# Four norm boundaries on 512 tokens, worked in two groups of 256 tokens

## The edit

`HALVED` names four boundaries: into the even mixer (`mix`), into the second feed-forward of layer 0 (`ffn2`), into the first of layer 1 (`ffn1`) and into the odd mixer (`odd`). There the last units of the stage before and the first pair of the stage behind are multiplied by two groups of 256 tokens, and the chain of the norm runs once for each group. The four modulation units that TensorE multiplied at `ffn1` stand beside the up products of the following feed-forward.

```diff
-MOD_BESIDE = {("ffn1", 0): ((0, 8, 5), (0, 18, 5)), ("ffn2", 0): ((1, 4, 5), (1, 14, 5)), ("ffn1", 1): ((1, 28, 4), None)}
-MOD_AT_NORM = {"mix": (0, 28, 4, 3, 4), "ffn2": (0, 32, 8, 5, 6), "ffn1": (1, 24, 4, 3, 4)}
+MOD_BESIDE = {("ffn1", 0): ((0, 8, 5), (0, 18, 5)), ("ffn2", 0): ((1, 4, 5), (1, 14, 5)), ("ffn1", 1): ((1, 24, 5), (1, 34, 1))}
+MOD_AT_NORM = {"mix": (0, 28, 4, 3, 4), "ffn2": (0, 32, 8, 5, 6)}
+HALVED = ('mix', 'ffn2', 'ffn1', 'odd')
+ROWS_FIRST = {"mix": 3, "ffn2": 5}
```

TensorE at the end of the stage before (`out_tail` does the same with the blocks of its last unit), and in the first pair of the stage behind, where `second` is `half_sum(1)` and `rows` the rest of the modulation rows:

```diff
+                def unit(added):
+                    part(0, 0)
+                    part(1, 0)
+                    part(0, 1)
+                    half_sum(0, added)
+                    part(1, 1, lambda: half_spread(0))
+                    c.units += 2
+                return tail_of(name, unit)
...
+                unit(0, 0)
+                second()
+                rows()
+                unit(1, 0, lambda: half_spread(1))
+                unit(0, 1)
+                unit(1, 1)
```

The sums, and what VectorE does in the norm:

```diff
+            def half_sum(p, added):
+
+                pe.wait_ge(S("sq_added"), added)
+                pe.wait_ge(S("root_ready"), c.of["norm"])
+                for t in range(NT * p, NT * p + NT):
+                    m = nc.tensor.matmul(ps[:, 4, t:t + 1], ss[:, t * P:(t + 1) * P], K("ones")[:, 0:1],
+                                         start=True, stop=True)
+                m.then_inc(S("ss_mm"), 1)
...
+                def pieces(p, among={}):
+                    dve.wait_ge(S("rstd_mm"), c.of["norm"] + 1)
+                    c.add(norm=1)
+                    for k in range(DC + 2):
+                        if k < DC:
+                            product(k, p)
+                        if k >= 2:
+                            low(k - 2, p)
+                        if k in among:
+                            among[k]()
+                def add_second():
+                    if name == "ffn2":
+                        add(0, 1)
+                    add(1, 1)
+                    squares(0, 1)
+                if name != "ffn2":
+                    dve_split(dve, 0, 0, c.units, (0,))
+                    add(0, 1)
+                reciprocal(0)
+                if name != "ffn2":
+                    dve_split(dve, 0, 0, c.units, (1,))
+                pieces(0, {2: add_second, 4: lambda: squares(1, 1)})
+                if at_norm:
+                    norm_mods_copy(at_norm)
+                if name == "odd":
+                    return lambda: reciprocal(1), lambda: pieces(1)
+                dve_split(dve, 0, 1, c.units + 1, (0,))
+                reciprocal(1)
+                dve_split(dve, 0, 1, c.units + 1, (1,))
+                pieces(1)
```

More of the change, by code:

```diff
@@ L1057, in ss_sum, with half_spread @@
                     norm_rows(at_norm, *MOD_AT_NORM[at_norm][3:])
+            def half_sum(p, added):
[5 more added lines that the diff above has]
+                m.then_inc(S("ss_mm"), 1)
+            def half_spread(p):
+                pe.wait_ge(S("rstd_col"), c.of["norm"] + 1)
+                for t in range(NT * p, NT * p + NT):
+                    m = nc.tensor.matmul(ps[:, 5, t * P:(t + 1) * P], rstd_col[:, t:t + 1].to_broadcast([P, P]), ident,
+                                         start=True, stop=True)
+                m.then_inc(S("rstd_mm"), 1)
+                c.add(norm=1)
@@ new lines, in tail_of, with down_tail, part @@
+            def tail_of(name, unit):
+                added = c.of["blocks"] + DC + CREDIT
+                c.add(blocks=DC + 2)
+                unit(added)
+                if name in MOD_AT_NORM:
+                    norm_rows(name, 0, ROWS_FIRST[name])
+                second = lambda: half_sum(1, added + 2)
+                rows = lambda: name in MOD_AT_NORM and norm_rows(name, ROWS_FIRST[name], MOD_AT_NORM[name][2])
+                return second, rows
+            def down_tail(name, half):
+                def part(s, p, among=None):
+                    cols = slice(p * T, (p + 1) * T)
+                    if p == 0:
+                        pe_banks_free(pe, c, 0, s)
+                    for h in range(2):
+                        if p == 0:
+                            pe_half_ready(pe, c, 0, s, h)
+                        w_h, w_l = half_of(c.units + s, s, h, half // 2, P)
+                        for j in range(half // 2):
+                            k = h * (half // 2) + j
+                            m = three(ps[:, 2 * s + p, 0:T], w_h[:, j, :], w_l[:, j, :], hid_h[:, k, cols], hid_l[:, k, cols],
+                                      k == 0, k == half - 1)
+                        if p:
+                            m.then_inc(S("mm_done"), 1)
+                        if among and h == 0:
+                            among()
+                    if p == 0:
+                        m.then_inc(S("half_mm"), 1)
+                def unit(added):
[6 more added lines that the diff above has]
+                return tail_of(name, unit)
@@ new lines, in out_tail, with part, unit @@
+            def out_tail(name):
+                def part(p, b, h):
+                    to = ps[:, 7, b * T:(b + 1) * T] if p else ps[:, 2 + b, 0:T]
+                    cols = slice(p * T, (p + 1) * T)
+                    w_h, w_l = half_of(c.units + 1, 1, h, DC // 2, 256)
+                    for j in range(DC // 2):
+                        k = h * (DC // 2) + j
+                        m = three(to, w_h[:, j, b * P:(b + 1) * P], w_l[:, j, b * P:(b + 1) * P], xh[:, k, cols], xl[:, k, cols], k == 0, k == DC - 1)
+                    return m
+                def unit(added):
+                    pe_blocks(pe, c, 0, 0, DC, 2 * T, xh, xl, 2, 256)
+                    pe_banks_free(pe, c, 0, 1)
+                    for h in range(2):
+                        pe_half_ready(pe, c, 0, 1, h)
+                    for b in range(2):
+                        for h in range(2):
+                            m = part(0, b, h)
+                        m.then_inc(S("half_mm"), 1)
+                    part(1, 0, 0)
+                    part(1, 0, 1)
+                    half_sum(0, added)
+                    part(1, 1, 0).then_inc(S("mm_done"), 1)
+                    half_spread(0)
+                    part(1, 1, 1).then_inc(S("mm_done"), 1)
+                    c.units += 2
+                return tail_of(name, unit)
@@ new lines, in pair_by_halves, with unit @@
+            def pair_by_halves(ready, second, rows, parts_of):
+                base = c.of["norm_hi"] - 2 * DC
+                def unit(s, p, among=None):
+                    cols = slice(p * T, (p + 1) * T)
+                    if p == 0:
+                        pe_banks_free(pe, c, 0, s)
+                    for k in range(DC):
+                        if p == 0:
+                            ready(s, k)
+                        if s == 0:
+                            pe.wait_ge(S("norm_lo"), base + p * DC + k + 1)
+                        for b in range(2):
+                            w_h, w_l = parts_of(s, b, k)
+                            m = three(ps[:, 2 * s + b, cols], w_h, w_l, xh[:, k, cols], xl[:, k, cols], k == 0, k == DC - 1)
+                        if among and k == DC // 2 - 1:
+                            among()
+                        if p and k % 4 == 3 and ready is by_chunks:
+                            m.then_inc(S("mm_done"), 1)
+                    if p and ready is not by_chunks:
+                        m.then_inc(S("mm_done"), 2)
+                unit(0, 0)
[4 more added lines that the diff above has]
+                unit(1, 1)
@@ new lines, in by_chunks, with by_blocks, chunk_weights, block_weights @@
+            def by_chunks(s, k):
+                if k % 4 == 0:
+                    pe_half_ready(pe, c, 0, s, k // 4)
+            def by_blocks(s, k):
+                if k == 0:
+                    for g in range(2):
+                        pe_half_ready(pe, c, 0, s, g)
+            def chunk_weights(s, b, k):
+                w_h, w_l = half_of(c.units + s, s, k // 4, DC // 2, 256)
+                return w_h[:, k % 4, b * P:(b + 1) * P], w_l[:, k % 4, b * P:(b + 1) * P]
+            def block_weights(s, b, k):
+                w_h, w_l = half_of(c.units + s, s, b, DC, P)
+                return w_h[:, k, :], w_l[:, k, :]
@@ L1165, in ffn, with even @@
                         pairs_of(pe, c, pairs, up, first=p0 == 0, before=rows_before, unroll=bool(part))
-                    pairs_of(pe, c, 4, down, first=True, before=rest)
+                    by_tail = n == 1 and tail in HALVED
+                    pairs_of(pe, c, 4 - by_tail, down, first=True, before=rest)
                     c.hidden += half
                 if opened == OPENING:
-                    pe.wait_ge(S("bcast_ready"), 1)
+                    pe.wait_ge(S("small_ready"), 2)
+                if by_tail:
+                    return down_tail(tail, half)
                 ss_sum(n_tok // P, 1, at_norm, 2 if n_tok == T else 4)
-            def even():
+            def even(by_halves):
```

(163 more changed lines are left out.)

155 lines of the change are left out of this document (108 added, 47 removed).

## The computation

```python
def _prenorm(h, gain, shift, scale):
    return _rmsnorm(h, gain) * (1.0 + scale) + shift

for layer in range(DEPTH):
    last = layer == DEPTH - 1
    sh1, sc1, g1, shm, scm, gm, sh2, sc2, g2 = _modulation(c, ada_w[layer], ada_b[layer])
    csh1, csc1, cg1, cshm, cscm, cgm, csh2, csc2, cg2 = _modulation(c_ctx, ada_w[layer], ada_b[layer])
    h = h + 0.5 * g1 * _swiglu(_prenorm(h, norm_ffn1[layer], sh1, sc1), ffn1_w_in[layer], ffn1_w_out[layer])
    hc = hc + 0.5 * cg1 * _swiglu(_prenorm(hc, norm_ffn1[layer], csh1, csc1), ffn1_w_in[layer], ffn1_w_out[layer])
    zl = _prenorm(h, norm_mix[layer], shm, scm) @ w_in
    zc = _prenorm(hc, norm_mix[layer], cshm, cscm) @ w_in
    ...
    h = h + gm * (mix_l @ mix_w_out[layer])
    h = h + 0.5 * g2 * _swiglu(_prenorm(h, norm_ffn2[layer], sh2, sc2), ffn2_w_in[layer], ffn2_w_out[layer])
    if not last:
        hc = hc + cgm * (mix_c @ mix_w_out[layer])
        hc = hc + 0.5 * cg2 * _swiglu(_prenorm(hc, norm_ffn2[layer], csh2, csc2), ffn2_w_in[layer], ffn2_w_out[layer])
```

## Baseline

| what | value |
|---|---|
| median of 3 runs | 2962.35 us (2955.85 to 2962.42) |
| the profiled execution, and its span | 2958.74 us, 2957.0 us |
| TensorE matmul busy | 2901.9 us (98%) |
| VectorE, ScalarE busy | 1931.6 us (65%), 1315.2 us (44%) |
| a product matmul of 512 columns, start to start | 0.2275 us (401.03 to 405.56, 20 steps) |
| one of 256 columns, start to start | 0.118 us (1650.11 to 1652.11, 17 steps) |
| into `mix`: last product's start, first product | 405.56, 414.67 |
| into `ffn2`: last product's start, rows, sums, first product | 659.60, 659.92, 666.01, 671.78 |

### Profiler output for the unedited kernel

The page is one execution under the profiler, slowest core; times in us unless marked ns, Lnnn a source line. Parts: engine busy times, 40 slices in busy tenths (PEclk is TensorE's granted clock), DMA queues, the critical chain, the costliest instruction groups (busy, mean ns, idle before and its releaser), DMA issues.

```text
span 2957.0 us, 51029 instructions
## 1 busy us (share of the span) xinstructions
PE 2901.9 (98%) x19572; PEld 2561.2 (87%) x19572; DVE 1931.6 (65%) x3058; ACT 1315.2 (44%) x1952; POOL 0.2 (0%) x4
## 2 busy tenths in 40 slices
PE   9999999999999999999999999999999999999999
PEld 6888878887788878888888999999899999998998
DVE  5856763647748676334676667677776776787666
ACT  4332333423222332223335656555655555556555
POOL 0000000000000000000000000000000000000000
PEclk9999999999999999999999999999999999999999
DMA  8635642055546545332323666455456655554564
GB/s 248 199 116 176 191 128 85 30 157 157 162 138 184 167 143 150 102 94 85 114 86 97 181 177 177 135 164 171 144 148 199 177 145 155 163 168 140 162 190 139
DMA packets 614437, 439.36 MB, mean 149 GB/s; under 512 B 22172, under 2 KB 578040, under 8 KB 614136
## 3 DMA queue, kind: packets, MB, share of 16 engines
q1 hardware_dynamic: 613268, 436.70, 50.0%
q10 hardware_dynamic: 996, 0.23, 0.0%
HBM read 430.84 MB, written 1.05 MB: 146 GB/s over the span
## 4 chain that ended last, share of the span: by engine, by line
PE 88%; DVE 8%; ACT 2%; issue 1%; SPq 1%; DMA 1%; DVEq 0%; ACTq 0%
PE ps L478 27%; PE ps L479 26%; PE ps L480 26%; DVE wlo L427 2%; ACT whi L420 1%; PE ps L1838 1%; DMA raw<-ffn_w_in 1%; DVE normed L2730 1%; PE ps L1850 1%; SPq L747 1%; PE ps L895 1%; PE ps L1818 1%; DVE xl L2722 1%; PE ps L1000 0%; PE ps L1304 0%
## 5 line engine op out<-in xcount | busy, mean ns | idle before, releaser
L478 PE MATMUL ps<-xh,whi 128*128 128x256 f32 (+1 forms) x3744 | 1206.8, 322 | 23.7 <-DVE xl L2722 4.5
L479 PE MATMUL ps<-xl,whi 128*128 128x256 f32 (+1 forms) x3744 | 1185.5, 317 | 0.0
L480 PE MATMUL ps<-xh,wlo 128*128 128x256 f32 (+1 forms) x3744 | 1185.4, 317 | 0.0
L427 DVE TENSOR_TENSOR wlo<-raw,whi 128x1024 fp32r<-128x1024 f32 x732 | 868.3, 1220 | 177.5 <-ACT whi L420 174.5
L420 ACT ACTIVATE whi<-raw 128x1024 fp32r<-128x1024 f32 x731 | 747.9, 1054 | 457.7 <-PE ps L480 385.4
L478 PEld LDWEIGHTS ps<-xh,whi 128*128 128x128 f32 x3744 | 706.3, 189 | 107.0 <-issue 43.2
L480 PEld LDWEIGHTS ps<-xh,wlo 128*128 128x128 f32 x3744 | 705.3, 188 | 50.9
L479 PEld LDWEIGHTS ps<-xl,whi 128*128 128x128 f32 x3744 | 705.6, 188 | 48.2
L478 PE MATMUL ps<-hid_h,whi 128*128 128x512 f32 (+1 forms) x1056 | 353.3, 335 | 0.0
L480 PE MATMUL ps<-hid_h,wlo 128*128 128x512 f32 (+1 forms) x1056 | 351.9, 333 | 0.0
L479 PE MATMUL ps<-hid_l,whi 128*128 128x512 f32 (+1 forms) x1056 | 351.8, 333 | 0.0
(11 more groups left out here) (387 smaller groups left out, 2612.6 us busy)
## 6 DMA issues: line engine op xcount, KB each, us to landing
raw<-ffn_w_in SPq DMA_DIRECT2D x176, 512.0 KB, 5.5
mod_pair<-ada_w SPq DMA_DIRECT2D x48, 1024.0 KB, 5.3
raw<-w_in SPq DMA_DIRECT2D x96, 512.0 KB, 4.5
raw<-w_ffn_in SPq DMA_DIRECT2D x88, 512.0 KB, 4.7
raw<-w_gate SPq DMA_DIRECT2D x64, 512.0 KB, 4.0
mod_w<-ada_w SPq DMA_DIRECT2D x24, 1024.0 KB, 10.5
raw<-ffn_w_out SPq DMA_DIRECT2D x64, 384.0 KB, 4.0
raw<-ffn_w_out SPq DMA_DIRECT2D x64, 320.0 KB, 3.7
```

What stands on the lines that cost most here:

```text
L427: nc.vector.tensor_tensor(split_at(unit, wlo, s, h), raw[:, s, h, :], split_at(unit, whi, s, h).bitcast(F32), ALU.subtract).then_inc(S("lo ...
L478: nc.tensor.matmul(dst, w_h, x_h, start=start, stop=False)
L479: nc.tensor.matmul(dst, w_h, x_l, start=False, stop=False)
L480: return nc.tensor.matmul(dst, w_l, x_h, start=False, stop=stop)
```

## Expected

TensorE was taken to bound the kernel, 2901.9 of 2957.0 us busy. Boundary gains of about 2, 1, 4 and 3 us, plus 2.5 from moved units (partly in the 4), sum to about 10 us: likeliest 2951 us, range 2942 to 2961.

## On the chip

Run time stayed within half a per cent, up by 0.31%.

The changed kernel took 2968.28 us (median of 12 runs, 2962.65 to 2972.45), the kernel before 2959.99 us (12 runs): a ratio of 1.0031, 95% interval 1.0022 to 1.0039, so 8 to 9 us slower where 9 to 11 us faster had been forecast.

What follows compares the result with a forecast made beforehand.

Steps and rivals of the forecast that it cites:

- moved modulation units: Four units moved from the boundary into layer 1: save 3.9 us of rows, cost about 1.3 us; 2.5 us gained.
- The gain itself: At the four boundaries, waits filled with the other half's products: about 2, 1, 4 and 3 us gained.
- a rest of waiting: At each boundary, VectorE needs about 7.7 us for a half, TensorE 5.7; 0.5 to 2 us of stall stay.
- The way to the other side: VectorE behind after the split norm, weight halves late at each boundary, 1.3 us each: 2972 us; slower by over 0.3%: 0.09.
- VectorE falling behind under the moved units: Beside moved units, VectorE has about 21 us of work per 21.8 us pair and may fall behind after the split norm.
- A small term: At each boundary, 256-column products cost 0.0085 us more per split product, 60 to 156 of them: 0.5 to 1.3 us.

## Afterwards

### Why the prediction was wrong

The main cause: two splits of the next stage's weights on ScalarE and VectorE stand where, in the new order of TensorE's work, their waits become TensorE's. Ahead of the second feed-forward the split stood in front of the sums of squares already, and its weights came late already, but 4.5 us of modulation rows on TensorE hid that; the change moved these rows behind the sums, and TensorE waited 5.77 us. At three boundaries the second split stands behind work that waits for TensorE, and TensorE waited 1.8 to 3.0 us for it. With both splits moved, and the two groups of tokens, the 256-column products and the moved modulation units left as they were, the kernel took 2944.3 us instead of 2968.3 us, a ratio to the kernel before of 0.9959 instead of 1.0031. So nothing of the grouping itself made the kernel slower.

- **The gain itself was there, about as large as forecast.** The prediction counted about 2, 1, 4 and 3 us for the four boundaries (even mixer, second feed-forward, first feed-forward of layer 1, odd mixer), from waits filled with the other group's products. With both splits moved the four boundaries gave 3.8, 2.0, 3.6 and 1.9 us (by the start of the same matmul before and behind each), about 11 in all, and the kernel became 12 us faster by its ratio where 9 to 11 had been said. The sum was right for a kernel in which the weights are ready, in part by luck: the even mixer gave nearly twice its term, the second feed-forward twice, the odd mixer two thirds.

- **The step that failed: "a rest of waiting" was sized by VectorE's pieces alone.** The prediction set 7.7 us of VectorE's work for a group against 5.7 us of TensorE's and left 0.5 to 2 us of stall. It did not go through the order in which ScalarE and VectorE reach their weight splits. Measured were waits of 1.77, 5.77 with 2.96, and 2.65 us at the first three boundaries, and the low clock behind most of them, which no term held.

- **The first place, into the second feed-forward: 9 us.** There the next weights' split stood ahead of the last additions and squares, before and after the change. The weights landed late, behind eight 1 MB modulation tiles in the same DMA queue: ScalarE idled 4.92 us for them, VectorE 7.20 us for ScalarE, and TensorE 5.77 us for the sum of squares, which needed neither. TensorE then ran at a granted clock of 0.50 (1.2 GHz) for 7.1 us and took 3.3 us longer for the same work. The Trainium skill, "TensorE: Matmul & The Clock Gate", section "HAM oscillation — how this bites in real kernels", tells of a kernel whose waits send TensorE back to half rate, so that the next work starts cold; this trace agrees, with 1.00 before the wait and 0.50 behind it. In the kernel before ScalarE and VectorE waited nearly as long (4.69 and 6.97 us), but the sums came behind 4.5 us of modulation rows, and only 1.57 us of waiting showed; the change put the rows behind the sums. With this split alone moved behind the root the wait was gone and the kernel took 2959.8 us. Putting the rows back in front of the sums was not tried.

- **The order of the queue.** That the weights stood behind the modulation tiles is read from the trace (tiles issued from 624.30 on, weights from 643.16, first split of the weights at 653.83); a kernel with the loads in another order was not tried. The Trainium skill, "DMA: Bandwidth & Descriptors", section "Queues, rings and completion order", says that each DMA engine takes a ring's descriptors in order, which fits.

- **The second place, at three boundaries: about 10 us.** The second weights of the first pair were split half ahead and half behind the second group's root on ScalarE, and on VectorE around its reciprocal and, at two of the boundaries, behind the copy of the modulation rows. Root and copy wait for what TensorE does only when it has multiplied the first unit for the first group, and TensorE needs these weights right behind that. It waited 1.77, 2.96 and 2.65 us, and behind the last two the mean clock was 0.61 and 0.62. With these splits alone moved ahead, the stretch from the second group's sums to the first matmul behind its spreading was 9.6 us shorter over the three boundaries, and the kernel took 2957.1 us. The odd mixer, whose second split already stood ahead, had no such wait.

- **The way to the other side was named, but priced too low and thought unlikely.** The prediction gave 2972 us for weight halves that come late, at 1.3 us each; they came late, at 1.8 to 3.0 us at three boundaries and by way of the sums at 5.8 us at one, and the low clock came on top. It also named VectorE falling behind under the moved units; that did not show: no wait for their sums appears in the list of TensorE's waits in the changed kernel.

- **The moved modulation units** were forecast to save 3.9 us of rows and cost 1.3. In the traces the rows they replace took 3.7 us (1041.62 to 1044.34 and 1045.33 to 1046.33), and the up products of the first half behind them 0.7 us more (112.0 to 112.7 us), with one more sum and its rows in the second half, about 1.0 us. So some 2 us were saved where 2.5 had been forecast. This is read from traces; no run took it alone.

- **A small term.** The prediction counted 0.0085 us more for each matmul split in two, from 0.2275 us for 512 columns. The same 20 steps (401.03 to 405.56) give 0.2265, and in the changed kernel's split stretch matmuls of 256 columns start 0.120 us apart (652.34 to 654.38, 17 steps), so it is about 0.0135 us, or 0.8 to 2.1 us for 60 to 156 of them instead of 0.5 to 1.3. This does not decide the outcome.

- **Left open.** Part of the differences lies in code that the change leaves alone, where the clock fell in one execution and not in another. From the even mixer's gates to its end the kernel before took 165.3 us at a mean granted clock of 0.99; the changed kernel, and the one with both splits moved, took 163.8 us at 1.00. In the odd mixer's attention the kernel before took 143.8 us at 0.99, the changed kernel 145.5 at 0.96, and the one with both splits moved 143.4 at 1.00. So of the 15.1 us by which the trace with both moved is shorter than that of the kernel before, about 11 lie at the four boundaries, and 2.1 us that the changed kernel loses behind the odd boundary are mostly (1.7 us) the clock in the attention. What makes the clock fall there was not tested.

### What to carry to other kernels

When work is moved so that one engine no longer waits, walk the instruction order of the engines that feed it: a weight split in front of the chain that the bottleneck waits for is free only while its data are there, as the 5.77 us wait here shows. Put it behind the last instruction that the bottleneck waits for, and ahead of the first one that waits for the bottleneck. Look also at what filled the old gap: modulation rows that had covered a late transfer covered nothing once they stood behind the sums.

### What was not expected of the hardware

A wait of TensorE cost more than its length: after 5.77 us the granted clock was 0.50 for about 7 us, 3.3 us of loss more. After 2.65 and 2.96 us of waiting the mean clock of the following 4.4 us was about 0.6, and 24 matmuls of 256 columns took 4.4 us instead of 2.9. After the 1.77 us wait into the even mixer the clock stayed at 1.00 in the changed kernel, while in the run with only the first split moved it was 0.61 behind the same wait, and the 24 matmuls took 4.4 us.
